# Two matmuls that nothing reads, ahead of each pair of rows' scores in neighbourhood attention

**Profiler page.** One profiled execution on the slowest core, in us unless ns is written; L12 is line 12 of the kernel. 1 busy time (PEld: TensorE's weight loads), 2 busy tenths in 40 slices (PEclk: granted clock), 3 DMA queues, 4 the chain that ended last, 5 costly groups with the idle time before them and its releaser, 6 DMA issues.

```text
span 4460.7 us, 64887 instructions; the slowest of 8 cores (4431.7 to 4460.7 us)
## 1 busy us (share of the span) xinstructions
PE 3613.4 (81%) x20021; PEld 1745.0 (39%) x20021; DVE 2748.0 (62%) x3636; ACT 2066.2 (46%) x3544; POOL 920.1 (21%) x1033
## 2 busy tenths in 40 slices
PE   4454498967529998699999999899208799999999
PEld 1101244422216663355555444344103355555444
DVE  3333685246536668788888644354449788888322
ACT  0134633135306667666666444334347666666211
POOL 1000000000150000144444200335122244444000
PEclk9998599959855559899999999899659899999999
DMA  5686413368763206555544465334676434424565
GB/s 73 121 204 168 109 17 52 87 205 276 245 188 90 63 2 189 147 91 95 93 84 69 126 179 170 89 106 126 199 212 185 133 73 78 77 59 83 138 179 144
DMA packets 469770, 560.33 MB, mean 126 GB/s; under 512 B 177296, under 2 KB 395224, under 8 KB 452121
## 3 DMA queue, kind: packets, MB, share of 16 engines
q1 hardware_dynamic: 272426, 462.85, 33.7%
q0 software_dynamic: 197008, 93.34, 16.2%
HBM read 426.57 MB, written 206.10 MB: 142 GB/s over the span
## 4 chain that ended last, share of the span: by engine, by line
PE 51%; DVE 20%; DMA 15%; issue 6%; ACT 4%; SPq 2%; POOL 2%; DVEq 1%; ACTq 0%; POOLq 0%
PE psall L1827 14%; PE psall L1804 14%; PE psall L1996 5%; DMA hbuf<-c_rs_h 3%; DVE f_g L1868 3%; DMA hbuf<-o_rs_h 3%; DVE f_u L1868 3%; DVE f_u L1871 3%; DVE f_g L1871 3%; PE psall L737 3%; DMA BdK<-f_stg 2%; DVE p_t L679 2%; PE psall L389 2%; POOL yS L1234 1%; PE psall L2008 1%
## 5 line engine op out<-in xcount | busy, mean ns | idle before, releaser
L1804 PE MATMUL psall<-hnT,f_wg 128*128 128x458 bf16 (+1 forms) x3168 | 678.9, 357 | 17.1 <-DMA f_wu<-ffn_w_up 17.1
L1804 PE MATMUL psall<-hnT,f_wu 128*128 128x458 bf16 (+1 forms) x3168 | 676.7, 356 | 0.0
L1790 POOL TENSOR_TENSOR f_stg<-f_g,f_u 128x456 bf16<-128x456 f32 (+1 forms) x396 | 456.1, 1152 | 703.6 <-DVE f_u L1871 684.9
L1827 PE MATMUL psall<-f_wd,f_a 128*128 128x512 bf16 x2560 | 575.1, 380 | 5.6 <-DVE f_u L1871 5.6
L1804 PEld LDWEIGHTS psall<-hnT,f_wg 128*128 128x128 bf16 x3168 | 305.6, 97 | 323.9 <-issue 25.8
L1804 PEld LDWEIGHTS psall<-hnT,f_wu 128*128 128x128 bf16 x3168 | 307.5, 97 | 305.5 <-issue 2.0
L1846 ACT ACTIVATE f_u<-psall,f_fb,f_fw 128x456 f32<-128x456 f32 (+1 forms) x396 | 288.6, 729 | 225.4 <-PE psall L1804 222.4
L1827 PEld LDWEIGHTS psall<-f_wd,f_a 128*128 128x128 bf16 x2560 | 249.6, 98 | 302.7 <-issue 8.7
L1852 ACT ACTIVATE f_g<-f_g 128x456 f32<-128x456 f32 (+1 forms) x396 | 230.7, 582 | 197.7 <-DVE f_g L1871 171.2
L1567 DVE SCALAR_TENSOR_TENSOR f_rs_t<-psall,f_rs_s,f_rs_gg 128x1024 f32<-128x1024 f32 x64 | 82.2, 1284 | 389.4 <-ACT f_rs_s L1535 389.4
L1846 ACT ACTIVATE f_g<-psall,f_fb,f_fw 128x456 f32<-128x456 f32 (+1 forms) x396 | 286.3, 723 | 57.5 <-PE psall L1804 40.1
(11 more groups left out here) (246 smaller groups left out, 6039.2 us busy)
## 6 DMA issues: line engine op xcount, KB each, us to landing
actT<-f_stg SPq DMA_DIRECT2D x40, 1024.0 KB, 4.1
f_a<-actT SPq DMA_DIRECT2D x32, 1280.0 KB, 8.5
f_rs_h<-hbuf SPq DMA_DIRECT2D x64, 512.0 KB, 4.4
m_w<-w_mod POOLq DMA_DIRECT2D x48, 512.0 KB, 7.3
f_dec<-c_decay SPq DMA_DIRECT2D x16, 1024.0 KB, 10.6
BdK<-f_stg SPq DMA_DIRECT2D x64, 256.0 KB, 2.5
pn_h<-x SPq DMA_DIRECT2D x32, 512.0 KB, 3.8
Bd<-h_stg SPq DMA_DIRECT2D x64, 256.0 KB, 2.7
```

The source lines that it names most:

```text
L1790: pool.tensor_tensor(out=stg[j % 2][:, s:s + n], in0=gu[i % 4][0][:, 0:n], in1=gu[i % 4][1][:, 0:n], op=ALU.mult).then_inc(fu_a.h, 1)
L1804: mm = pe.matmul(ps[m % NB][:, 0:n + 2], wgu[j % 3][half][:, kc, :], hnT[:, kc, s:s + n + 2], start=(kc == 0), stop=(kc == KC - 1))
L1827: mm = pe.matmul(rs.y(i)[:, hf * 512:(hf + 1) * 512], lt, wd[:, j, hf * 512:(hf + 1) * 512], start=(j == 0), stop=(j == NFF - 1))
```

**Timings so far.**

| what | value |
|---|---|
| median, lowest, highest of 3 runs | 4464.87, 4462.34, 4838.69 us |
| profiled execution | 4462.22 us, span 4460.7 us on its slowest core (core 4) |
| spans of the eight cores | 4431.7 to 4460.7 us |
| mean granted TensorE clock of the cores | 0.886 to 0.889 |
| PE, DVE, ACT, POOL busy over the span | 81%, 62%, 46%, 21% |
| attention on core 4, first to last local scores | 1330.4 to 1669.7 us |
| score matmuls of 128 columns (L1342) | x800, 303 ns each |
| value matmuls of 65 columns (L1376) | x768, 245 ns each |

**Task.**

```python
# per layer: norm -> mixer -> residual -> norm -> ConvFFN -> residual
# layer 0's mixer: Hyena long convolution (512 channels) beside neighbourhood attention (8 heads x 64)
def one_row(r):                      # 64 rows of 64 tokens
    rs = jnp.clip(r - wr // 2, 0, rows - wr)          # a window of 8 rows of keys
    s_loc = jnp.einsum('bjqhd,brjkhd->bhjqrk', q_blk, k_blk) + bias
    s_loc = jnp.where(col_ok, s_loc, NEG_BIG)         # 16 columns of keys for each query
    s_ctx = jnp.einsum('bjqhd,bchd->bhjqc', q_blk, kc)   # 256 context tokens
    p = jax.nn.softmax(jnp.concatenate([s_loc, s_ctx], axis=-1), axis=-1)
    return (jnp.einsum('bhjqrk,brjkhd->bjqhd', p_loc, v_blk)
            + jnp.einsum('bhjqc,bchd->bjqhd', p_ctx, vc))
```

**Change tried.** Ahead of the local scores of each iteration, behind the wait for the score banks, TensorE multiplies the identity (128 rows by 128 columns) by the first 512 columns of the keys, once into each of the two banks. The score matmuls that follow write the same banks with `start=True`, so the two products are overwritten and never read. Nothing else differs.

```diff
                         if n >= 2:
                             pe.wait_ge(at_e.h, at_e.at(n - 1))
+
+                        for hh in range(2):
+                            pe.matmul(loc(n)[:, hh, :], ident[:], kj[pb][:, 0:512], start=True, stop=True)
                         for b in range(4):
                             for hh in range(2):
```

**After the run.** Slower: a run takes 1.8% more time than it did.

| what | before | after |
|---|---|---|
| median, lowest, highest | 4468.36, 4462.34, 4838.69 us (4 runs) | 4556.55, 4531.43, 4674.63 us (4 runs) |
| profiled execution, span of its slowest core | 4462.22 us, 4460.7 us | 4550.86 us, 4549.3 us |
| attention, first to last of its bias additions, eight cores | 338.6 to 339.2 us | 385.6 to 424.7 us |

The kernel is slower: the ratio is 1.0183, with a 95% interval of 1.0124 to 1.0242, so whether by more or by less than 2% stays open. Executions in which the cores of one die, or of both, show a lower granted clock and take longer, as in the highest time of each kernel, are left out of the ratio, of the times of the experiments and of what is read from their cores; the medians of the table are of all four runs.

A forecast was written before the change was run, and what follows sets the result against it. TensorE was taken to bound attention, and VectorE once the clock rose to 1.00. Saving 128 x (2.67 - 2.1) = 73 us, less a few for low-clock stretches, gave 4400 us, with a range of 4372 to 4574 us.

The forecast's parts named there:

- TensorE bounds attention at a clock of 0.50: In attention before the change, TensorE was held to be the limit, busy for 58.72 of 60 us.
- The added columns cost 0.86 us an iteration as long as the clock stays low: On TensorE's path in attention, 1,024 columns at 0.43 us per 512 add 110 us over 128 iterations.
- The added matmuls probably lift the clock to 1.00 for the stage: In attention, full-array bursts in every iteration raise TensorE's clock from 0.50 to 1.00; chance about 6 in 10.
- the sign: Whether the whole kernel gets faster or slower; 4400 us was predicted, faster than before.
- At the full clock TensorE's 3.53 us become 1.77 us, VectorE becomes the bound, an iteration takes 2.1 us and the stage saves 73 us: In attention at clock 1.00, VectorE's 1.69 us of work plus gaps sets 2.1 us, against 2.67 us before.
- The halving: TensorE's attention iteration, 2.67 + 0.86 us at clock 0.50, takes half that at 1.00, about 1.77 us.
- An alternating clock lands between the two cases: If attention's clock switches between 0.50 and 1.00, the kernel's time lies between 4400 and 4568 us.
- the bad case: Attention's clock stays at 0.50 and TensorE pays for nearly all added columns: 4465 + 103 = 4568 us.

**Why the prediction was wrong.**

The main cause of the outcome: with two added matmuls the clock alternates between 0.50 and 1.00 and is at 0.50 for 70% of attention's time on average (58 to 87% by core). There TensorE is the bound, and every iteration pays for the added 1,024 columns in full: 3.59 us in place of 2.73 us in the middle of a head pair (in its inner 25 iterations of 32). The number that shows it: a third such matmul, which holds the clock at 1.00 for 98% of the stage and more on every core, brings the kernel back to 4470 to 4471 us from 4531 to 4562 us, level with the kernel before.

- **TensorE bounds attention at a clock of 0.50.** Right. Before the change it was busy for 58.72 of 60 us there.
- **The added columns cost 0.86 us an iteration as long as the clock stays low.** Right. In the middle of head pairs it was 3.59 us in place of 2.73 us, and 0.43 us with one added matmul.
- **The added matmuls probably lift the clock to 1.00 for the stage.** This is the step that decided the sign, and it failed. They raised it only around the ends of head pairs, and held it from there for 2 to 38 iterations. The reason given was that every other stage whose matmuls fill the array runs at the full clock. That was misread: in the kernel before, matmuls of 128 rows by 64 columns ran at 0.50 from 1206 to 1218 us, with TensorE busy for 7.15 of 12 us. It also says nothing of a mixture in which most matmuls still use 64 rows or are 65 columns wide. Put over 64 rows in place of 128, the two matmuls left the clock at 0.50 on every core for all of the stage, which took 428 us where the change took 386 to 425 us. Given to the ends of head pairs alone, they raised it for a few iterations that soon fell back. The direction of the idea was sound, as fuller matmuls do raise the clock; the amount was not, and nothing in the trace before told two from three.
- **At the full clock TensorE's 3.53 us become 1.77 us, VectorE becomes the bound, an iteration takes 2.1 us and the stage saves 73 us.** Mis-sized by much. An inner iteration at 1.00 took 2.63 us, only 0.10 us less than before the change, so that a clock held high with two would have saved an estimated 127 x 0.10 = 13 us. Two terms failed. The halving did: at 1.00 TensorE was busy for 2.43 us of such an iteration and not 1.77, as the local scores shrink to 0.72 of their time (1.15 to 0.83 us), not to half. And VectorE, busy for 1.64 us, was not the bound: the remaining 0.2 us are waits in a ring that goes through bias addition, exponential, copy, values, added matmuls and scores and takes 5.21 us for two iterations. The two limits lie close together, since with as many columns moved ahead of the wait for the exponential, out of that ring, an inner iteration still took 2.58 us at 1.00, nearly all of it TensorE's own work.
- **An alternating clock lands between the two cases.** It was named as a possibility and was what happened, but it had no time of its own. It lies much nearer to the bad case: the low-clock iterations lose 0.87 us, the high-clock ones win 0.1 to 0.2 us, so even an equal split would have lost. The measured time falls inside the range of 4372 to 4574 us, which had been stretched over both cases; that is no merit of the mechanism, and the forecast of a faster kernel was wrong.

The Trainium skill, page "TensorE: Matmul & The Clock Gate", section "What's actually happening", says that the gate follows how busy the engine has recently been. Read as busy time, that does not agree with the traces here, and the measurement decides: TensorE was busy for 60.00 of 60 us at a clock of 0.51 in the kernel after, and for 55.40 of 60 us at 1.00 with three added matmuls.

**What to carry to other kernels.**

Work added to raise TensorE's clock is paid in full for as long as the clock stays low, so an amount that is slightly too small is worse than either none or more: here one and two added matmuls of 512 columns cost 45 and 62 us in the attention stage, three cost 1 us and four 15 us. Before adding any, ask what an iteration would take at the full clock with the added work in it; small and cut matmuls did not halve here, a ring of waits through other engines does not shrink with the clock, and where the answer is no better than today's time, the best case is a draw. Read the granted clock per iteration and per core and not only as a mean over the stage, since an alternating clock shows up as cores that run the same instructions in different times.

**What the runs showed of the hardware.**

- The same instructions took 385.6 us on one core and 424.7 us on another, where the two had agreed to within 0.6 us before. Where the clock alternates, a core's time depends on when it falls, and the slowest of eight cores is what is measured.
- Raising and holding differ. With two added matmuls ahead of the scores no core's clock rose in the middle of a head pair, yet once up it was held there for up to 38 iterations. What ended such a stretch after 6 iterations on one core and after 22 on another was not found.
- Rows count and not only columns: two added matmuls of 512 columns raised the clock for 13 to 42% of the stage over 128 rows and not once over 64 rows (one run of that kernel).
- Busy time is no guide to the clock: 60.00 of 60 us stayed at 0.50 with the added matmuls over 64 rows, and 55.40 of 60 us held 1.00 with three over 128 rows.
